# Router products on unscaled residual rows, with the normalization's factors folded into the router's weights and logits

**Trace summary.** One profiled execution on the slowest core, in us unless ns is written; L12 is line 12 of the kernel. 1 busy time (PEld: TensorE's weight loads), 2 busy tenths in 40 slices (PEclk: granted clock), 3 DMA queues, 4 the chain that ended last, 5 costly groups with the idle time before them and its releaser, 6 DMA issues.

```text
span 1282.9 us, 15214 instructions
## 1 busy us (share of the span) xinstructions
PE 1195.9 (93%) x4951; PEld 640.1 (50%) x4951; DVE 660.9 (52%) x1418; ACT 377.5 (29%) x960; POOL 187.3 (15%) x281
## 2 busy tenths in 40 slices
PE   5999999999999999997999987998889998899997
PEld 3566656666656654444344433444554444444432
DVE  2368667677686764356322344158765425432235
ACT  2134444444444421030221113113264442122110
POOL 1012323232323230001000020101200000100002
PEclk9999999999999999997999998999999999899999
DMA  9940983716526334695899978000380006599995
GB/s 328 338 126 25 365 298 116 254 69 200 201 69 245 143 152 152 252 364 220 347 423 421 420 298 267 0 1 1 85 309 1 1 34 259 200 414 422 421 418 213
DMA packets 102425, 284.51 MB, mean 222 GB/s; under 512 B 18407, under 2 KB 51479, under 8 KB 86096
## 3 DMA queue, kind: packets, MB, share of 16 engines
q1 hardware_dynamic: 82816, 246.18, 51.1%
q10 hardware_dynamic: 13488, 21.52, 5.0%
q0 software_dynamic: 6048, 15.91, 3.5%
HBM read 270.76 MB, written 27.33 MB: 232 GB/s over the span
## 4 chain that ended last, share of the span: by engine, by line
PE 66%; issue 11%; DVE 9%; DMA 4%; ACT 3%; DVEq 3%; SPq 2%; POOL 1%; ACTq 0%; POOLq 0%
PE bank L752 53%; DMA wts<-in_moe_w 3%; PE bank L923 2%; DVE work L1790 2%; DMA work<-in_ada_w 1%; PE bank L1321 1%; PE bank L1101 1%; DVE wts L1790 1%; PE bank L1063 1%; SPq L467 1%; POOL work L742 1%; ACT xn L1741 1%; DVE xn L2394 1%; PE bank L1334 1%; ACT work L1407 1%
## 5 line engine op out<-in xcount | busy, mean ns | idle before, releaser
L752 PE MATMUL bank<-wts 128*128 128x512 f32 (+1 forms) x1312 | 458.6, 502 | 7.0 <-DVE x_res L2272 6.5
L752 PE MATMUL bank<-wts,work 128*128 128x512 f32 (+1 forms) x1088 | 378.2, 599 | 13.5 <-DVEq L2184 6.8
L752 PEld LDWEIGHTS bank<-wts 128*128 128x128 f32 x1312 | 245.3, 191 | 183.0 <-issue 167.9
L752 PEld LDWEIGHTS bank<-wts,work 128*128 128x128 f32 (+1 forms) x1088 | 147.6, 167 | 218.1 <-issue 204.2
L1790 DVE SCALAR_TENSOR_TENSOR work<-work,bank 128x256 f32<-128x256 f32 x58 | 24.3, 419 | 172.7 <-ACT work L1625 151.8
L752 PE MATMUL bank<-work 128*64 128x512 f32 (+2 forms) x336 | 105.1, 578 | 7.8 <-DVE work L2148 4.6
L1407 ACT ACTIVATE work<-bank 128x512 f32<-128x512 f32 (+2 forms) x122 | 63.6, 538 | 157.7 <-PE bank L752 114.8
L1790 DVE SCALAR_TENSOR_TENSOR work<-work 128x512 f32<-128x512 f32 (+5 forms) x123 | 94.1, 766 | 27.3 <-ACT work L1694 19.2
L1790 DVE SCALAR_TENSOR_TENSOR wts<-wts,cond 128x1024 f32<-128x1024 f32 x68 | 87.8, 1292 | 4.1
L1625 ACT ACTIVATE work<-bank 128x256 f32<-128x256 f32 x26 | 10.0, 384 | 227.9 <-PE bank L752 227.9
L712 POOL DMA_INDIRECT work<-xn_rows,work x26 | 26.1, 1004 | 261.4 <-PE bank L1101 217.0
(11 more groups left out here) (244 smaller groups left out, 1314.1 us busy)
## 6 DMA issues: line engine op xcount, KB each, us to landing
wts<-in_moe_w SPq DMA_DIRECT2D x90, 1024.0 KB, 22.8
wts<-in_ada_w SPq DMA_DIRECT2D x10, 4096.0 KB, 13.6
work<-in_moe_w SPq DMA_DIRECT2D x24, 1024.0 KB, 24.0
wts<-in_ssd_w_in SPq DMA_DIRECT2D x15, 1024.0 KB, 10.8
xn<-in_moe_w SPq DMA_DIRECT2D x12, 1024.0 KB, 15.7
slot_rows<-work ACTq DMA_DIRECT2D x24, 512.0 KB, 7.9
wts<-in_ssd_w_in SPq DMA_DIRECT2D x16, 512.0 KB, 12.1
work<-running_sums ACTq DMA_DIRECT2D x32, 256.0 KB, 3.9
```

Source lines behind the costliest of these rows:

```text
L752: return pe.matmul(out, lhsT, rhs, start=(k == 0), stop=(k == n - 1))
```

**Timings so far.**

| | before |
|---|---|
| time, median of 3 runs | 1287.15 us (1284.45 to 1289.9) |
| the profiled execution's own time | 1284.68 us |
| its span | 1282.9 us |
| TensorE matmul busy | 1195.9 us (93%) |
| VectorE busy | 660.9 us (52%) |
| ScalarE busy | 377.5 us (29%) |
| HBM read, written | 270.76 MB, 27.33 MB |

**Computes.**

```python
def rms_norm(x):
    xf = x.astype(jnp.float32)
    return (xf * lax.rsqrt(jnp.mean(xf * xf, axis=-1, keepdims=True) + EPS)).astype(x.dtype)

def hierarchical_moe(h, w_group, b_group, w_expert, b_expert, w1, w3, w2):
    b, l, d = h.shape
    t = h.reshape(-1, d)
    g_prob = jax.nn.softmax((t @ w_group + b_group).astype(jnp.float32), axis=-1)
    g_val, g_idx = lax.top_k(g_prob, 1)
    e_logits = (t @ w_expert + b_expert).astype(jnp.float32).reshape(-1, MOE_GROUPS, MOE_EXPERTS_PER_GROUP)
    ...

        x = x + gate_m * y
        h = rms_norm(x) * norm_ffn[i] * (1.0 + scale_f) + shift_f
        x = x + gate_f * hierarchical_moe(h, moe_w_group[i], moe_b_group[i], moe_w_expert[i], moe_b_expert[i],
                                          moe_w1[i], moe_w3[i], moe_w2[i])
```

**Modification.** For the second normalization of each layer TensorE turns the residual rows `x` themselves, and the copies out of PSUM carry no factor and no bias: one instruction each in place of four. VectorE multiplies the router's weights by the column factor `acol` (`router_columns`) and sums weight times shift over the columns into `rsh`; a product with ones (`shifted_router`) adds it over the partitions, and `router_bias` adds it to the biases. The row factor `rstd` multiplies the logits. The scaled rows are still made, for the store. In the first layer the copies are reordered, the constants of the routing come earlier, and columns 10 and 11 move behind the gate, on a copy (`late_parts`) of their PSUM bank; in the second layer `shifted_router` stands before the last tile's output projection.

```diff
@@ -76,7 +76,7 @@
     "n_sq": NT, "n_rs": NT, "n_xn": NT, "n_col": 1, "n_tr": KD, "n_ev0": KD // 2, "n_ev1": KD // 2,
-    "pe_gate": 2, "d_gate": 2, "x_up": NT,
+    "a_late": 1, "d_rsh": 1, "pe_rsh": 1, "d_rtw": 1, "pe_gate": 2, "d_gate": 2, "x_up": NT,
     "xn_stored": 16 * NT, "rt_in": 80, "pe_rt": 1, "d_g": 1, "d_e": 1, "a_r": 2, "d_m": 2, "pe_rank": 1, "d_r": 2 * NT,
@@ -98,6 +98,7 @@
     "d_pick": ("d_v", 1), "pe_pick": ("pe_dt", 1), "a_pick": ("a_dt", 1), "d_last": ("d_a", 1), "pe_sc": ("pe_cs", 2),
+    "a_late": ("a_dec", 1), "d_rsh": ("d_par", 1), "pe_rsh": ("pe_par", 2), "d_rtw": ("d_dt", 1),
     "out_stored": ("first_w", 48), "wq0_in": ("x_in", 16), "wkv0_in": ("sums_stored", 16),
@@ -227,6 +228,7 @@
         rtb = sb("rtb", [P, NG + NE])
+        rsh = upto[:, 0:NG + NE]
         work = sb("work", [P, 18944])
@@ -296,6 +298,7 @@
         rt_parts = yo[0][:, 0:SEQ]
+        late_parts = yo[1][:, 0:2 * GC]
         SETS = NT * (1 + NG)
@@ -787,12 +790,16 @@
-                pe.wait_ge(sem(f"n_xn.{i}"), count(f"n_xn.{i}", tt + 1))
+                if i == 2:
+                    pe.wait_ge(sem(f"n_xn.{i}"), count(f"n_xn.{i}", tt + 1))
+                else:
+                    pe.wait_ge(sem(f"x_up.{i}"), count(f"x_up.{i}", tt + 1))
+                rows = xn if i == 2 else x
                 if i > 1 and tt > 1:
...
                     for k in range(4):
-                        last = pe.transpose(tile_bank(i, tt, hh)[:, k * P:(k + 1) * P], xn[:, tt, 4 * hh + k:D:KD], ident[:])
+                        last = pe.transpose(tile_bank(i, tt, hh)[:, k * P:(k + 1) * P], rows[:, tt, 4 * hh + k:D:KD], ident[:])
                     last.then_inc(sem(f"n_tr.{i}"), 1)
@@ -1057,6 +1064,11 @@
+            def shifted_router(l, b):
+
+                pe.wait_ge(sem(f"d_rsh.{l}"), count(f"d_rsh.{l}", 1))
+                pe.matmul(bank[b][:, 0:NG + NE], ones[:], rsh, start=True, stop=True).then_inc(sem(f"pe_rsh.{l}"), 1)
+
@@ -1064,8 +1076,10 @@
                 i = 1 + 2 * l
-                pe.wait_ge(sem(f"rt_in.{l}"), count(f"rt_in.{l}", 80))
                 tile_out(i, 2)
+                if l == 0:
+                    shifted_router(0, 5)
+                pe.wait_ge(sem(f"d_rtw.{l}"), count(f"d_rtw.{l}", 1))
                 narrow_tokens(router_bank(l), rtw, slice(0, 3 * P), normed_columns(i))
@@ -1157,6 +1171,8 @@
                 pe.wait_ge(sem(f"d_idx.{l}"), count(f"d_idx.{l}", 1))
+                if l == 0:
+                    pe.wait_ge(sem("a_late.0"), count("a_late.0", 1))
                 turn_rows(0)
@@ -1388,6 +1404,7 @@
                     project_out(u // 4 - 1, u % 4)
+            shifted_router(1, 5)
             for q in range(4):
@@ -1419,13 +1436,17 @@
-                if tt == 0:
+                if i == 2 and tt == 0:
                     act.wait_ge(sem(f"n_col.{i}"), count(f"n_col.{i}", 1))
                 act.wait_ge(sem(f"n_tr.{i}"), count(f"n_tr.{i}", 2 * tt + 1))
-                for k in range(4):
-                    act.activation(normed_columns(i)[:, k, tt * P:(tt + 1) * P], tile_bank(i, tt, 0)[:, k * P:(k + 1) * P], ACT.Identity,
-                                   bias=modcol[:, 3 * i, k:k + 1], scale=acol[:, i, k:k + 1])
-                act.drain().then_inc(sem(f"n_ev1.{i}"), 1)
+                if i == 2:
+                    for k in range(4):
+                        act.activation(hT[:, k, tt * P:(tt + 1) * P], tile_bank(i, tt, 0)[:, k * P:(k + 1) * P], ACT.Identity,
+                                       bias=modcol[:, 3 * i, k:k + 1], scale=acol[:, i, k:k + 1])
+                    act.drain().then_inc(sem(f"n_ev1.{i}"), 1)
+                else:
+                    copy(normed_columns(i)[:, 0:4, tt * P:(tt + 1) * P], tile_bank(i, tt, 0)[:].rearrange("p (k t) -> p k t", k=4)
+                         ).then_inc(sem(f"n_ev1.{i}"), 1)
@@ -1590,6 +1611,7 @@
                     square(1, 2)
+                    tile_out(1, 2)
                     square(1, 3)
@@ -1597,10 +1619,14 @@
                     tile_out(3, 1)
-                tile_out(i, 2)
+                    tile_out(3, 2)
                 act.wait_ge(sem("rows_set"), 16 * (-(-(OVER + 1) * P // SEQ)))
...
                 parts_out(2 + 2 * l, rt_parts, router_bank(l))
+                if l == 0:
+                    act.wait_ge(sem("pe_ada"), 3)
+                    copy(late_parts, bank[0][:]).then_inc(sem("a_late.0"), 1)
+                act.wait_ge(sem(f"n_col.{i}"), count(f"n_col.{i}", 1))
                 act.wait_ge(sem(f"d_g.{l}"), count(f"d_g.{l}", 1))
@@ -1828,10 +1854,31 @@
                 dve.wait_ge(sem(f"n_tr.{i}"), count(f"n_tr.{i}", 2 * tt + 2))
-                for k in range(4):
-                    dve.tensor_scalar(normed_columns(i)[:, 4 + k, tt * P:(tt + 1) * P], tile_bank(i, tt, 1)[:, k * P:(k + 1) * P],
-                                      acol[:, i, 4 + k:5 + k], modcol[:, 3 * i, 4 + k:5 + k], ALU.mult, ALU.add)
-                dve.drain().then_inc(sem(f"n_ev0.{i}"), 1)
+                if i == 2:
+                    for k in range(4):
+                        dve.tensor_scalar(hT[:, 4 + k, tt * P:(tt + 1) * P], tile_bank(i, tt, 1)[:, k * P:(k + 1) * P],
+                                          acol[:, i, 4 + k:5 + k], modcol[:, 3 * i, 4 + k:5 + k], ALU.mult, ALU.add)
+                    dve.drain().then_inc(sem(f"n_ev0.{i}"), 1)
+                else:
+                    dve.tensor_copy(normed_columns(i)[:, 4:8, tt * P:(tt + 1) * P],
+                                    tile_bank(i, tt, 1)[:].rearrange("p (k t) -> p k t", k=4)).then_inc(sem(f"n_ev0.{i}"), 1)
+
+            def router_columns(l):
+
+                i = 1 + 2 * l
+                dve.wait_ge(sem(f"rt_in.{l}"), count(f"rt_in.{l}", 80))
+                dve.tensor_scalar(rsh, rtw[:, 0, 0:NG + NE], modcol[:, 3 * i, 0:1], None, ALU.mult)
+                for k in range(1, KD):
+                    dve.drain()
+                    last = stt(rsh, rtw[:, k, 0:NG + NE], modcol[:, 3 * i, k:k + 1], rsh, ALU.mult, ALU.add)
+                last.then_inc(sem(f"d_rsh.{l}"), 1)
+                dve.drain()
+                dve.tensor_tensor(rtw[:], rtw[:], bc(acol[:, i], 32), ALU.mult).then_inc(sem(f"d_rtw.{l}"), 1)
+
+            def router_bias(l):
+
+                dve.wait_ge(sem(f"pe_rsh.{l}"), count(f"pe_rsh.{l}", 1))
+                dve.tensor_tensor(rtb[:], rtb[:], bank[5][:, 0:NG + NE], ALU.add)
@@ -2060,19 +2107,31 @@
+            def routing_constants():
+
+                dve.memset(row_base[:, 0], 0.0)
+                dve.tensor_scalar(row_base[:, 1], bc(row64[:], NT), 1.0 / P, None, ALU.mult)
+                dve.tensor_scalar(same_expert, rep(pref[:, 0, :], NE), float(NT), None, ALU.is_lt)
+                dve.memset(base2[:, 0:1], float(NP * P - HALF))
+                dve.drain()
+
...
             scaled(1, 1)
+            router_columns(0)
             mixed(2)
...
             tile_out(1, 2)
+            tile_out(1, 3)
             scaled(1, 3)
-            tile_out(1, 3)
+            dve.wait_ge(sem("pe_ada"), 3)
+            router_bias(0)
+            routing_constants()
@@ -2092,23 +2151,10 @@
                 i = 1 + 2 * l
-                if l == 0:
-                    dve.wait_ge(sem("pe_ada"), 3)
-                    ada_out(10, 0, gatebc[:, 0:GC], gatebc[:, GC:GC + KD], bank[0])
-                    dve.drain()
-                    ada_out(11, GC, gatebc[:, 0:GC], gatebc[:, GC:GC + KD], bank[0])
-                    dve.drain()
-
-                dve.memset(row_base[:, 0], 0.0)
-                dve.tensor_scalar(row_base[:, 1], bc(row64[:], NT), 1.0 / P, None, ALU.mult)
-                dve.tensor_scalar(same_expert, rep(pref[:, 0, :], NE), float(NT), None, ALU.is_lt)
-                dve.memset(base2[:, 0:1], float(NP * P - HALF))
-                dve.drain()
-
                 dve.wait_ge(sem(f"pe_rt.{l}"), count(f"pe_rt.{l}", 1))
-                dve.wait_ge(sem(f"rt_in.{l}"), count(f"rt_in.{l}", 80))
-                tt_(logits.rearrange("p (t s) e -> p t (s e)", s=1 + NG), bank[4][:, 0:80].rearrange("p (t e) -> p t e", e=20),
-                    rep(rtb[:], NT), ALU.add)
+                by_token = logits.rearrange("p (t s) e -> p t (s e)", s=1 + NG)
+                tt_(by_token, bank[4][:, 0:80].rearrange("p (t e) -> p t e", e=20), bc(rstd[:, i], NG + NE), ALU.mult)
+                tt_(by_token, by_token, rep(rtb[:], NT), ALU.add)
                 onehot(oh1, logits, mx1)
@@ -2172,6 +2218,11 @@
                 gate(i, (2, 3), gatebc)
+                if l == 0:
+                    dve.wait_ge(sem("a_late.0"), count("a_late.0", 1))
+                    for n in range(2):
+                        ada_out(10 + n, n * GC, mh1, hid[:, 0:KD], late_parts)
+                        dve.drain()
@@ -2439,15 +2490,16 @@
             scale_columns(3)
+            router_columns(1)
             for tt in range(3):
                 scaled(3, tt)
+            router_bias(1)
```

(7 more changed lines are left out.)

**Outcome.** The edit hardly moved the run time (+0.45%).

The changed kernel takes 1293.3 us (median of 20 runs, 1289.24 to 1296.43), against 1287.07 us (20 runs, 1282.95 to 1290.21). The ratio is 1.0045, with an interval of 1.0035 to 1.0054: slower by 5.8 us (0.0045 x 1287.07), at least by 4.5.

What follows compares the result with a forecast made beforehand. The prediction took TensorE to bound the kernel (93% of the span) except at the two routers, and summed 1287.15 - 1.4 (first router) + 2.7 (second router) to about 1288.5 us, range 1283.5 to 1292.5.

Steps and rivals of the forecast that it cites:

- The wait: Second router, before the last projection: TensorE waits for VectorE's folded weights, start near 1061.5 instead of 1058.00.
- the price of that wait: Second router: about 3.5 us added, all on TensorE's path; about 2.7 net with the shorter tail.
- The first layer: First router: earlier expert choice, about half of the gain paid back, net about 1.4 us off.
- The first expert choice: First router: comes 2.7 us earlier, with products beginning at about 572.8 instead of 574.22.
- The two modulation columns: First router: now between the gate's copies and the first expert tile's affine copies, paying back about half of the gain.
- The second router's tail: Second router, after the last projection: shorter copies take off about 0.8 us.
- The way to the slower side that was named: Later store of the last normalized tile delays first expert weights, second stall grows: 1295 us; chance of slower 0.10.

**Why the prediction was wrong.**

The prediction was 1288.5 us, no change, with a range of 1283.5 to 1292.5; it was 1293.3, slower by 0.45% (interval 0.35 to 0.54%) and 0.8 us above the range.

**The main cause** is one wait in the second layer. TensorE has to do the folded shift's product (`shifted_router`, with ones, on the sum of weight times shift) ahead of the last tile's output projection, and VectorE can only deliver the operand after the residual of the tile before, the scale column and eight dependent operations of 20 columns. TensorE is idle for 4.41 us instead of 0.87, its granted clock falls to half in that time, and the projection's 32 products take 16.55 us instead of 13.97. With that one product moved into the middle of the projection the kernel took 1284.9 us, 0.9992 of the kernel before (0.9978 to 1.0006); with the wait alone put into the kernel before it took 1292.9 us, 1.0066 of it (1.0041 to 1.009).

**The wait was forecast, and nearly at its size.** The prediction put the projection's start at 1061.5 instead of 1058.00, 3.5 us added. In the trace the wait adds 4.0 us (a start at 1064.35 instead of 1058.00, of which 2.4 us were there already by the preceding projection, whose last products began at 1055.79 instead of 1053.42). The prediction called the operand the folded weights; what TensorE waits for is the folded shift, by the same eight operations.

**The step that failed is the price of that wait**: "about 3.5 us added, all on TensorE's path" was taken as the whole cost, with the products behind it at the speed of the trace before. They ran at a clock of 0.50 for their first 4 us and at 0.84 over the projection, which costs another 2.6 us (16.55 less 13.97). With TensorE kept busy in the same wait by four idle products, the clock stayed at 1.00, the projection took 13.98 us and the kernel 1288.14 us, 1.0018 of before. In the two traces that have the 4.4 us of idle time, that of the changed kernel and that of the kernel before with the wait alone, the projection ran at 0.84 and 0.85; in the other four it ran at 1.00. So the clock follows from the idleness and is not chance. The Trainium skill's page "TensorE: Matmul & The Clock Gate" says, under "HAM oscillation — how this bites in real kernels", that a wait between two groups of products can throttle TensorE, so that the next group starts cold; the trace agrees, with 0.50 granted from 1064 to 1068 us after the 4.41 us of idle time.

**The first layer was forecast 1.4 us faster; alone it measures as no change** (1285.2 us, 0.9998 of before, 0.9984 to 1.0012), which does not exclude 1.4. The path was not the one described. The first expert choice came 3.3 us earlier (2.7 forecast), and the gate's copies 4.7, since the routing's small products met a clock of 1.00 instead of 0.50 in this trace. The two modulation columns that now follow the gate were to pay back half of the gain. They cost less: the first expert block still began 3.8 us earlier, since before it had waited for ScalarE's copies as well (to 604.95, VectorE's to 604.30). What paid back was the clock: the block's products took 8.78 or 8.79 us for 7.09 in all four traces that hold the first layer's part, and at the end of the experts either the last down products (5.33 for 3.65, at 0.68) or the scatter's (10.18 for 7.11, at 0.70) ran at a low clock. What triggers the lower clock at these places was not tried.

**The second router's tail** was forecast 0.8 us shorter. With the one product moved it measures 0.65: from the projection's end to the first expert block 34.08 us (1075.22 to 1109.30) instead of 34.73 (1071.97 to 1106.70). In the changed kernel's own trace it is only 0.1 shorter (34.62, 1080.90 to 1115.52).

**The sum again, by these sizes**: -0.3 for the first layer (0.9998), 4.0 for the wait, 2.6 for the clock, -0.65 for the tail, together 5.65 us (6.2 with the changed kernel's own tail); measured 5.8, with 4.5 to 7.0 in the interval. That it comes so close is in part luck: the first layer's term alone is known to 1.8 us, and the others are read from single executions. Without the 2.6 the sum is 3.05 us, a time of about 1290.1, which lies inside the range. The way to the slower side that was named, late expert weights behind the store, with 1295 us, lies near the measured time but is not its cause: TensorE's waits for expert weights in the second layer came to 2.0 us, where they had been 2.1. In the first layer the changed kernel's trace has one such wait of 1.2 us, the kernel before none; none of the other three traces with the first layer's part has it, and it is small beside the 6.6 us at the second router.

**What to carry to other kernels.**

An idle gap of TensorE can cost more than its length: look at the granted clock of the stretch behind a gap of that size, and price the products there at half speed until it rises (here 2.6 us on top of 4.0). When a small product with a late operand has to go into a busy engine's program, put it behind work that is ready and ahead of its reader, not ahead of the next large group; one moved line was worth 6.8 us. Time won ahead of a stretch that runs at a changing clock is not yet time won at the end: 3.8 us at the first expert block were nothing measurable in the whole.

**What the runs showed of the hardware that was not expected.**

Idle products of which nobody reads the result are not only padding: with eight instructions of them (3.60 us) in a wait of unchanged length, the kernel was faster by 3.5 us than with the engine idle (1.0018 against 1.0045 of before).

A low clock came back at other places rather than going away. In the kernel before it was 0.50 in every stretch of 2 us from 586 to 598 us, under the routing's small products and the idle products that fill the router's wait, and the first block ran at 1.00 from 605.07 to 612.10. In the changed kernel it fell earlier (0.51 from 578 to 580 us), was at 1.00 from 582 to 588, low again from 588 to 596, and the idle products ended earlier; then it was 0.58 in the first 4 us of the block (601.30 to 605.30). That the routing's earlier end caused this is only argued.
